# A new order of splits and sums in a stick-breaking attention kernel

## The diff under test

The list of steps gets a new order; no instruction is added or dropped.

1. Pair 0's transposes of part 0 and 1 stand together ahead of pair 1's scores; units 0 and 1 of duo 1 are split between the scores' first and second part; the transpose of part 2 goes ahead of the third part.
2. The units of the second value group are split earlier: 0 and 1 around pair 1's `k` and `qg`, 2 and 3 where 1 and 2 stood. The ring of loads follows.
3. Unit 3 of duo 2 goes next to unit 2, and the second half of K's split for pair p + 2 (p = 1, 2, 5) ahead of the read of pair p + 1's K and of pair p's values. K of pair 5 is split behind the first tile of the second value group.
4. For p = 1, 2, 3 and 5, `o_read` and `gate` of pair p go behind the first part of pair p + 1's scores (`values_ahead`). On PE this leaves the order as it was; on ScalarE the two sigmoids and on VectorE scan and multiplication now precede the sums.

```diff
-              *turn(0, 0), ("z", 1, 0), ("z", 1, 1), *qg_splits(1, 0, 1), *tile(0, 6), *turn(0, 1), ("z", 1, 2), ("qg", 1, 0), ("qg", 1, 1),
-              *turn(0, 2), *v_tile(0, 7), *qg_splits(1, 2, 3), ("v_read", 0, 7)]
-
-    steps += [("k", 2, (0, 0)), ("qg", 1, 2), ("qg", 1, 3), *values(0), ("gate", 0, 0), *qg_splits(2, 0),
+              *turn(0, 0, 1), ("z", 1, 0), *qg_splits(1, 0, 1), ("z", 1, 1), *v_tile(0, 6), *turn(0, 2), ("v_read", 0, 6),
+              ("z", 1, 2), ("qg", 1, 0), ("qg", 1, 1), *v_tile(0, 7), *qg_splits(1, 2, 3), ("v_read", 0, 7), ("split_w", 1, (V_, 0))]
+
+    steps += [("k", 2, (0, 0)), ("qg", 1, 2), ("qg", 1, 3), ("split_w", 1, (V_, 1)), *values(0), ("gate", 0, 0), *qg_splits(2, 0),
...
-              *turn(1, 1, 2), *qg_splits(2, 1), k_split(3, 0), ("k", 2, (1, 1)), ("k_read", 2, 1), *values(1), ("gate", 1, 0),
-              k_split(3, 1), ("z", 2, 0)]
+              *turn(1, 1, 2), *qg_splits(2, 1), k_split(3, 0), ("k", 2, (1, 1)), k_split(3, 1), ("k_read", 2, 1), *values_ahead(1)]
...
-              *turn(2, 0), ("turn_qg", 3, 0), ("q_read", 3, 0), ("k", 3, (1, 0)), *turn(2, 1, 2), ("split_w", 1, (V_, 0)),
-              ("qg", 2, 0), ("qg", 2, 1), k_split(4, 0), *qg_splits(2, 2), ("k", 3, (1, 1)), ("k_read", 3, 1),
-              *qg_splits(2, 3), *values(2), ("gate", 2, 0), k_split(4, 1), ("z", 3, 0)]
-
-    steps += [("qg", 2, 2), ("z", 3, 1), ("qg", 2, 3), ("z", 3, 2), ("split_w", 1, (V_, 1)), ("k", 4, (0, 0)),
+              *turn(2, 0), ("turn_qg", 3, 0), ("q_read", 3, 0), ("k", 3, (1, 0)), *turn(2, 1, 2),
+              ("qg", 2, 0), ("qg", 2, 1), k_split(4, 0), *qg_splits(2, 2, 3), ("k", 3, (1, 1)), k_split(4, 1), ("k_read", 3, 1),
+              *values_ahead(2)]
+
+    steps += [("qg", 2, 2), ("z", 3, 1), ("qg", 2, 3), ("z", 3, 2), ("split_w", 1, (V_, 2)), ("k", 4, (0, 0)),
...
-              *turn(3, 1, 2), ("split_w", 1, (V_, 2)), ("k", 4, (1, 1)), ("k_read", 4, 1), *values(3), ("gate", 3, 0),
-              ("split_w", 1, (V_, 3)), *split(5, K_), ("z", 4, 0)]
-
-    steps += [*v_tile(1, 0), ("z", 4, 1), ("z", 4, 2), ("v_read", 1, 0), *qg_splits(3, 0, 1), *tile(1, 1), *tile(1, 2),
+              *turn(3, 1, 2), ("split_w", 1, (V_, 3)), ("k", 4, (1, 1)), ("k_read", 4, 1), *values_ahead(3)]
+
+    steps += [*v_tile(1, 0), ("z", 4, 1), ("z", 4, 2), ("v_read", 1, 0), *split(5, K_), *qg_splits(3, 0, 1), *tile(1, 1), *tile(1, 2),
...
-              ("k", 6, (1, 1)),
-              ("k_read", 6, 1), *values(5), ("gate", 5, 0), k_split(7, 1), ("z", 6, 0)]
+              ("k", 6, (1, 1)), k_split(7, 1),
+              ("k_read", 6, 1), *values_ahead(5)]
...
+def values_ahead(p):
+    return [("values", p, 0), ("values", p, 1), ("z", p + 1, 0), ("o_read", p, 0), ("o_read", p, 1), ("gate", p, 0)]
```

## What the kernel has to compute

```
q, k, v, g = split(x @ w_in, 4)                      # w_in: 1024 x 4096
z = (q . k) / 8                                      # per head
w = exp(log_sigmoid(z) + sum of log_sigmoid(-z) over the keys between key and query), past keys only
o = w @ v
y = (o * silu(g)) @ w_out                            # w_out: 1024 x 1024
out = layer_norm(2**0.25 * x + y) * ln_g + ln_b
```

## Where the time went without the edit

| | |
|---|---|
| median of three runs | 277.21 us |
| profiled execution, whole | 276.15 us |
| its span, first to last instruction, core 6 | 274.1 us |
| spans of the eight cores | 271.5 to 274.1 us |
| busy: PE, VectorE (DVE), ScalarE (ACT), GpSimd (POOL) | 95%, 63%, 49%, 10% of the span |
| moved by DMA | 28.32 MB, mean 103 GB/s |

### One profiled run, no edit

The page is one execution under the profiler, slowest core; times in us unless marked ns, Lnnn a source line. Parts: engine busy times, 40 slices in busy tenths (PEclk is TensorE's granted clock), DMA queues, the critical chain, the costliest instruction groups (busy, mean ns, idle before and its releaser), DMA issues.

```text
span 274.1 us, 3384 instructions; the slowest of 8 cores (271.5 to 274.1 us)
## 1 busy us (share of the span) xinstructions
PE 259.8 (95%) x1246; PEld 215.2 (79%) x1246; DVE 173.4 (63%) x261; ACT 134.8 (49%) x254; POOL 28.0 (10%) x38
## 2 busy tenths in 40 slices
PE   8899999999977999999999999999999999999990
PEld 8568888888855888887888887888888888888870
DVE  0355795138836616799598795243575556899865
ACT  2474754154632516766638761334433645677430
POOL 1440000000000003050050400000000021500200
PEclk9999999999995999999999999999999999999997
DMA  5999982600004552220244254000502222214302
GB/s 103 283 347 245 328 273 82 151 1 1 2 0 74 79 153 64 91 77 2 77 135 173 87 145 142 12 2 0 169 22 79 65 88 77 81 75 148 122 0 77
DMA packets 9087, 28.32 MB, mean 103 GB/s; under 512 B 1008, under 2 KB 1904, under 8 KB 9072
## 3 DMA queue, kind: packets, MB, share of 16 engines
q1 hardware_dynamic: 9072, 28.12, 35.1%
HBM read 27.59 MB, written 0.52 MB: 103 GB/s over the span
## 4 chain that ended last, share of the span: by engine, by line
PE 77%; DVE 9%; DMA 7%; ACT 3%; issue 2%; SPq 1%; DVEq 0%; ACTq 0%
PE ps L579 28%; PE ps L520 23%; PE ps L616 7%; PE ps L697 5%; PE ps L596 4%; PE ps L656 4%; PE ps L712 4%; DMA x_raw<-in_xT 3%; PE ps L672 3%; DMA w_raw<-in_w_v 2%; DVE w_lo L934 2%; DVE keep L978 2%; DMA w_raw<-in_w_qg 2%; ACT w_hi L753 1%; SPq L458 1%
## 5 line engine op out<-in xcount | busy, mean ns | idle before, releaser
L520 PE MATMUL ps<-x_hi,w_hi 128*128 128x512 f32 x112 | 43.7, 401 | 1.3 <-ACT x_hi L753 1.3
L579 PE MATMUL ps<-w_hi,x_hi 128*128 128x512 f32 x112 | 44.2, 394 | 0.0
L579 PE MATMUL ps<-w_hi,x_lo 128*128 128x512 f32 x112 | 43.7, 390 | 0.0
L579 PE MATMUL ps<-w_lo,x_hi 128*128 128x512 f32 x112 | 43.6, 389 | 0.0
L520 PE MATMUL ps<-x_lo,w_hi 128*128 128x512 f32 x112 | 42.6, 392 | 0.1
L520 PE MATMUL ps<-x_hi,w_lo 128*128 128x512 f32 x112 | 42.6, 390 | 0.0
L978 DVE TENSOR_TENSOR_SCAN keep<-keep,first 128x512 f32<-128x512 f32 (+1 forms) x24 | 30.9, 1290 | 11.7 <-ACT take L842 11.6
L753 ACT ACTIVATE w_hi<-w_raw 128x1024 fp32r<-128x1024 f32 (+2 forms) x30 | 26.1, 886 | 12.1 <-DMA w_raw<-in_w_v 6.9
L753 ACT ACTIVATE vv<-ps 128x512 fp32r<-128x512 f32 x16 | 9.6, 600 | 40.5 <-PE ps L579 38.6
L993 DVE TENSOR_TENSOR vv<-ps,vv 128x512 fp32r<-128x512 f32 x16 | 11.0, 691 | 25.3 <-ACT vv L753 25.1
L435 POOL TENSOR_TENSOR o_whole<-osum 128x128 f32<-128x128 f32 x7 | 4.7, 677 | 217.5 <-DVE osum L1007 217.5
(11 more groups left out here) (108 smaller groups left out, 435.3 us busy)
## 6 DMA issues: line engine op xcount, KB each, us to landing
w_raw<-in_w_qg SPq DMA_DIRECT2D x9, 512.0 KB, 5.3
x_raw<-in_xT SPq DMA_DIRECT2D x7, 512.0 KB, 7.5
w_raw<-in_w_out SPq DMA_DIRECT2D x7, 512.0 KB, 3.4
third_raw<-in_w_qg SPq DMA_DIRECT2D x5, 512.0 KB, 4.4
w_raw<-in_w_v SPq DMA_DIRECT2D x4, 512.0 KB, 7.0
w_raw<-in_w_k SPq DMA_DIRECT2D x4, 512.0 KB, 3.3
v_raw<-in_w_v SPq DMA_DIRECT2D x3, 512.0 KB, 11.6
qg_raw<-in_w_qg SPq DMA_DIRECT2D x2, 512.0 KB, 13.7
```

The lines of the kernel that those rows point to most:

```text
L520: mm = nc.tensor.matmul(ps[:, bank, :], w, x, start=(k == 0 and product == 0), stop=last)
L579: mm = nc.tensor.matmul(ps[:, PROJ[kt % 2], :], x, w, start=(k == 0 and product == 0), stop=(k == KT - 1 and product == 2))
```

## A guess before measuring

TensorE was taken to bound the kernel. Core 6: 274.1 - 7.0 - 0.2 + 0.6 = 267.5; core 0: 267.6; with 2.05 around the span 269.6, plus 1.06 to the median: 270.6 us, range 269.0 to 273.6.

## Timing with the edit

Faster: a run takes 2.5% less time than it did.

The changed kernel took 269.6 us (median of four, 269.52 to 271.62) against 277.1 of the kernel before in the same comparison: ratio 0.9749, 95% interval 0.9702 to 0.9795. Two later comparisons gave 0.9763 (0.9736 to 0.979) and 0.9768 (0.9721 to 0.9816). Some executions took 17 to 36 us longer with a lower granted clock on one or both dies; the times and ratios here are those of the others. The profiled execution took 269.59; the sum had said 269.6 for it. The median forecast was 270.6, which is 1.0 too high; the range was 269.0 to 273.6. The one execution of 271.62 has no trace, and what made it longer stays open.

A forecast was written before the change was run, and what follows sets the result against it.

The forecast's parts named there:

- Term A: At the projection of q and gate near 85 us, idle and half clock go: -7.0 us core 6, -5.8 core 0.
- rival 5: The moved splits wait for something else, such as their loads, so the time stays 277 us; chance 0.02.
- rival 3: The clock near 85 us falls even without the gap, only the gap goes: 273.5 us; chance 0.03.
- Term B: At value unit 2's split, an earlier load spares ScalarE's wait: -0.2 us on core 6, -0.9 on core 0.
- rival 4: Value unit 2's load holds up ScalarE: 17 us after issue eats the gain, 18 gives 281 us; chance 0.03.
- Term C: Sums behind the next first scores delay VectorE and q's part, 0.3 us twice: +0.6, bounds -0.4 to +1.4.
- Cost 0: At K's second half, split earlier: its read starts 0.5 to 0.7 us later, PE loses nothing, slack 0.5.
- A stretch of 0.27, no lock-out: VectorE's scans beside GpSimd's gate were said to be stretched by 0.27 us, not shut out for whole instructions.
- Rival 2: GpSimd's gate shuts VectorE out at two places, 3.6 us each less 0.4: 6.4, so 277.0 us; chance 0.02.
- cost 0: Second value group's units 0 and 1, split in pair 1's idle time, cost nothing; without that cover at most 2.4 us.

## Looking back

### Why the prediction was right, and where it was not

*Term A: right in mechanism, place and size.* On core 6, for which they were reckoned, the splits ended at 77.7 and 78.8, some 1.2 before their forecast of 78.8 and 80.0; the core itself had started 0.6 earlier. They came 2.0 or more before PE needed them, where a slack of 1.7 had been reckoned. (Core 1's 78.9 and 80.05 agree with the forecast by chance: its start was 1.25 later than core 6's.) The stretch gained 5.9 and 7.1 on cores 0 and 6, for 5.8 and 7.0. Part 1 alone gives the gain and the change without it none; rival 5 falls with that, and rival 3 with the filled gap.

*Term B: right.* Value unit 2's load needed 5.55 (6.15 assumed) and ScalarE did not wait. Core 0, which had most to win, lost 1.92 at this place before and 0.28 after; that is 1.6 for the 0.9 forecast, since the row of the transpose held only part of it: some 0.5 more was a wait for duo 2's last split, the smaller of the two waits in the row above it. The load took a third of the 17 us from which rival 4 would have decided.

*Term C: the sum right, but as what is left of two larger terms.* PE pays VectorE's delay at both places, as foretold: 0.30 at each (0.40 before, 0.70 after), 0.6 in all, for 0.6. The text did not part what works in opposite ways there. Splitting K's second half earlier, booked as "Cost 0", takes 0.40 from each place; putting the sums behind the scores adds 0.70. So part 4 by itself is a loss of 1.4, which part 3 hides in part. The forecast compared with the kernel before, where the first scan stood behind K's split as well; it did not ask what the early split would give with the sums left ahead of the scores. That the net came out at 0.6 is therefore partly luck.

*"A stretch of 0.27, no lock-out": misread.* VectorE and GpSimd do shut each other out, one whole instruction at a time. In the rows behind pair 1's values, the scan at 115.25 starts while GpSimd's operation of 114.85 to 115.64 is under way, and ends 1.08 after it; GpSimd's next operation starts inside that scan and ends 0.25 after it. The stretch of 0.25 comes from waiting for the rest of one short operation. So the rule that the prediction set aside here holds in these rows. Rival 2 still falls, by its price: it took the gate's 3.6 us at each place, but most of the gate's time is GpSimd's own waiting, and one of its operations alone takes 0.46. Measured is 0.41 at each place.

*Part 2, "cost 0": right for the change, but the reason was too short.* It reckoned only whether the new places had idle time. That part 3 needs these places, because a load of duo 2 waits for value unit 0's buffer, was not in it; with part 3 kept and part 2 undone the time is about 3 higher.

*The median and the slowest core.* The median's miss comes from the last step: 1.06, the distance of the profiled execution from the median shown, was added to a sum that was already 269.6. The changed kernel's median of 269.6 has no such distance from its profiled 269.59, and in the later comparisons the kernel before took 276.06 to 276.67, near its profiled 276.15. So the distance was no part of every execution; whether it was scatter or the chip is not shown. The gains in the three comparisons were 7.5, 6.4 and 7.0, for 6.6.

That the sum of 269.6 met the profiled execution so closely is luck in part. The two cores that it was made for came out 1.1 lower, at 266.5 (core 0) and 266.4 (core 6) for 267.6 and 267.5: behind their start they gained 7.2 and 7.1, where 6.1 and 6.6 had been reckoned, on core 0 mostly through term B. The slowest core was another one, core 1, whose first projection started 1.0 later than in the trace of before.

### What to carry to other kernels

When one wait of an in-order engine sits in front of work that others need, look for the instruction at the head of its queue that waits for something late, and move the needed work ahead of it; reckon the clock behind PE's idle time as part of the wait's price. Before a move is put at nothing, ask also which load gets its buffer from the moved step, and what stands behind that load. A step moved out of idle time into a full row is paid for, though its own work is no longer than it was. And when parts are moved together, reckon each against the change without it, not only against the kernel before: part 4 is a loss that the rest of the change covered.

### What the runs showed of the hardware

A wait of PE of about 2 us was followed by half the full clock on cores 3, 5 and 7 of one run (waits 1.8, 2.2 and 2.0; granted clock 0.51, 0.51 and 0.58 from 131 to 134 us), and was not on core 2 (2.0, clock 1.00); what tells them apart stays open. The wait of 4.0 in the kernel before was followed by half the full clock on all eight cores (0.50 to 0.75 from 84.3 to 90.2 us); filling it with discarded matmuls kept the clock at 1.00 on all of them.

GpSimd and VectorE take turns, a whole instruction at a time, when VectorE's instruction has both its inputs in SBUF. Over the 14 traces, all 1416 of the gates' operations that start while such an instruction runs end 0.24 to 0.33 us after it, so that they last 0.78 to 1.50. All 448 scans that start while such an operation runs end 1.08 to 1.18 after it; alone, a scan takes 1.22. Beside VectorE's instructions that take one input from PSUM (`wt`, `k_lo`), 872 operations of GpSimd took 0.45 to 0.47, as they do alone.
